# Token-major squares, a rebuilt first block, a paired last value tile and a rebuilt tail in a hybrid encoder kernel

## The diff under test

- Squares: a token-major copy of x is loaded too; ScalarE squares it with an accumulated sum per token; root and reciprocal are 128 by 3; GpSimd stores them to DRAM and loads them back broadcast to all partitions. `x_sum` and the squares' additions are gone.
- Block 0: x and wi arrive in matching contiguous pieces of one or two k-steps, wi's first two from ScalarE's queue; all three value tiles run side by side over k; wf is laid out and split head by head; GpSimd no longer splits. 14 warm-up products stand where 10 did, and v and f of the prefix rotate over five banks.
- Own block: the third value tile has 64 tokens of use; their high and low parts are put side by side as one 128-wide operand, two matmuls a k-step instead of three. Keys and masked scores of that tile are written twice, on both halves.
- Merge: the high part of m is made one step later. Spreading: the matmul reads the factors directly, broadcast, against the identity, without VectorE's `diag`. Tail: the same, and GpSimd multiplies the last two of eight output slices.

```diff
     def prep(b):
-        splits = [("x_split", b, q) for q in range(4)]
-        return ([[("x_square", b, 0)], [], [("x_sum", b, 0), splits[0]], splits[1:3], splits[3:]] if b == OWN ...
+        squares = [("x_square", b, i) for i in range(SUPER[b][1] // P)]
+        if b == OWN:
+            splits = [("x_split", b, q) for q in range(4)]
+            return [[], squares + [("x_rms", b, 0)], splits[:1], splits[1:2], splits[2:3], splits[3:]]
...
+    for k in range(KT):
+        out += [("x_first", 0, k), ("wi_split", 0, k)]
+    out += [("wf_split", 0, 0), ("lower_bound", 0, 0)] + [("x_square", 0, i) for i in range(SUPER[0][1] // P)]
+    out += [("wf_split", 0, 1), ("x_rms", 0, 0), ("wf_split", 0, 2), ("v_first", 0, 0)]
...
-WARM_UP = 10
+WARM_UP = 14
+X_PIECES = [[0], [1], [2, 3], [4, 5], [6, 7]]
+ROTATING = [(0, 1, 2), (0, 1, 2, 5, 6)]
...
     def _(sp):
+        for p in range(2, OPENING_PIECES):
+            load_piece(0, X_PIECES[p], x0_landed[p])
+            load_wi(sp, p)
+        load_wf(0)
+        load_rows(0)
+        for h in range(1, B_HEADS):
+            load_wf(h)
...
     def _(pool):
+        def spread_rms(b):
+            n = SUPER[b][1]
+            pool.wait_ge(rms_made, b + 1)
+            pool.dma_start(rms_rows[b, 0:n].rearrange("(p i) -> p i", p=P), rms[b % 2][:, 0:n // P]
+                         ).then_inc(rms_stored, 16)
...
+            pool.wait_ge(rms_stored, 16 * (b + 1))
+            pool.dma_start(rms_row[b % 2][:, 0:n], rms_rows[b:b + 1, 0:n].broadcast_to([P, n])
+                         ).then_inc(rms_spread[b % 2], 16)
+        for k in range(Y_ON_DVE, KT):
+            pool.tensor_tensor(res[:, k, :], res[:, k, :], y_factors[:], ALU.mult).then_inc(y_made_pool, 1)
...
     def _(act):
             if kind == "x_square":
+                act.activation(x_rows[:, s, :], x_rows[:, s, :], ACT.Square,
+                               accum_out=x_ssq[a % 2][:, s:s + 1]).then_inc(x_squared, 1)
...
             elif kind == "x_split" and a == OWN:
+                act.activation(x_pair[:, k, 0:CHUNK], x_raw[a % 2][:, k, PAIRED], ACT.Copy)
...
             elif kind == "yb":
-                act.wait_ge(branches_added, a + 1)
-                act.activation(m_hi[:, a, :], sig[:, 0, a, :], ACT.Copy).then_inc(merged_high, 1)
+                for j in [a - 1] * (a > 0) + [a] * (a == KT - 1):
+                    act.wait_ge(branches_added, j + 1)
+                    act.activation(m_hi[:, j, :], sig[:, 0, j, :], ACT.Copy).then_inc(merged_high, 1)
...
     def _(dve):
             elif kind == "f" and a < OWN:
+                if s == 0:
+                    dve.wait_ge(rms_spread[a % 2], 16 * (a // 2 + 1))
...
             elif kind == "y_times":
-                link(dve.reciprocal(rs[0:ROW, 0, :], rs[0:ROW, 0, :]))
-                diagonals(0, 0).then_inc(y_diag, 1)
+                dve.reciprocal(rs[0:ROW, 0, :], rs[0:ROW, 0, :]).then_inc(y_factor, 1)
-                for k in range(KT):
+                for k in range(Y_ON_DVE):
...
     def _(pe):
-            if kind == "x_sum":
-                pe.wait_ge(x_summed, a + 1)
-                for i in range(2):
-                    ins = pe.matmul(pb[bs[0]][:, 0:n], ones_r[:], acc_parts[:, i, 0:n], start=(i == 0), stop=(i == 1))
+            if kind == "v_first":
+                for k in range(KT):
+                    pe.wait_ge(x_high, k + 1)
+                    wait_wi_high(pe, k)
+                    for t, b in enumerate(banks):
+                        pe.matmul(pb[b][:], x_hi[0][:, k, t * P:(t + 1) * P], wi_hi[:, k, :], start=(k == 0), stop=False)
+                    pe.wait_ge(x_split, k + 1)
+                    ...
+                    pe.wait_ge(wi_low, k + 1)
+                    ...
...
+                    if (a, s) == (OWN, len(OWN_TILES) - 1):
+                        pe.matmul(pb[bs[0]][:], x_pair[:, k, :], wi_hi[:, k, :], start=(k == 0), stop=False)
+                        ins = pe.matmul(pb[bs[0]][:], x_pair[:, k, :], wi_lo[:, k, :], start=False, stop=(k == KT - 1))
...
+        def spread_out(bank, h):
+            for i in range(ROWS):
+                ins = pe.matmul(pb[bank][:, i * ROW:(i + 1) * ROW], rs[0:ROW, h, i:i + 1].broadcast_to([ROW, P]),
+                                ident[0:ROW, 0:ROW], start=True, stop=True)
```

More of the change, by code:

```diff
@@ L81, in tile_queries @@
     return max(t0 - OWN_COLS.start, 0), t0 + n - OWN_COLS.start
+KEY_TILES = [(i, slice(r, r + n), t0, n) for i, (t0, n) in enumerate(OWN_TILES) for r in range(0, P, n)]
+PAIRED = slice(OWN_TILES[-1][0], TS)
 def chunk_rows(c):
-    return c // 2, slice(CHUNK * (c % 2), CHUNK * (c % 2 + 1))
+    return (c // 2, slice(0, P)) if c == NCH - 1 else (c // 2, slice(CHUNK * (c % 2), CHUNK * (c % 2 + 1)))
 def chunk_cols(c):
@@ L125, with piece_of, x_at @@
 NB = len(BLOCKS)
-Y_PIECES = [slice(0, 1), slice(1, 3), slice(3, 5), slice(5, 7), slice(7, 8)]
-V_FIRST = 6
-WARM_UP = 10
+Y_ON_DVE = 6
+Y_PIECES = [slice(0, 1), slice(1, 3), slice(6, 7), slice(3, 5), slice(7, 8), slice(5, 6)]
+WARM_UP = 14
+X_PIECES = [[0], [1], [2, 3], [4, 5], [6, 7]]
 RING = 5
 AHEAD = 3
-PIECE = [slice(0, 1), slice(1, 2), slice(2, 4), slice(4, 6), slice(6, 8)]
-PIECES = len(PIECE)
+OPENING_PIECES = len(X_PIECES)
+def piece_of(k):
+    return next(p for p, ks in enumerate(X_PIECES) if k in ks)
+def x_at(b, k):
+    return P * KT * sum(n for _, n in SUPER[:b]) + P * k * SUPER[b][1]
 def steps():
@@ L170, in flush @@
                 left, kind = BEHIND[kind]
+                left += int(b == 0 and kind == "key_t")
                 lag.append((0 if (b, h) == (OWN - 1, B_HEADS - 1) else left, kind, b, h))
@@ L178, in steps @@
             out.append(step)
[L179 to L180 removed]
             if step[0] == "v":
                 out.append(("v_out", *step[1:]))
[L183 to L184 removed]
+            if (b, n) == (0, len(v) - 1):
+                out += [("wf_split", 0, 3)] + [s for early in nxt[:3] for s in early if s[0] != "x_square"]
+                nxt = [[s for s in nxt[2] if s[0] == "x_square"]] + nxt[3:]
             flush()
@@ L187, in steps @@
                 lag.append((0, "gates", *step[1:]))
+            if b == 0 and n < len(v):
+                continue
             out += nxt[0] if nxt else []
@@ L338, in program @@
     for i in range(RING):
-        w_hi.append(own(f"w_hi{i}", [P, KT, P], F32R))
+        t, at_pair = sb(f"w_hi{i}", [P, KT, P], F32R)
+        w_hi.append(t)
         t, at = sb(f"w_lo{i}", [P, KT, P], F32R)
@@ L351, in program @@
     kend_tok = [own(f"kend_tok{i}", [P, 3, P]) for i in range(2)]
[L353 to L357, removed]
+    rms_row = [own(f"rms_row{i}", [P, FULL]) for i in range(2)]
+    x_rows = own("x_rows", [P, FULL // P, D_MODEL])
     end_b = top[0]
@@ L368, in program @@
     sq, at_sq = zip(*(sb(f"sq{h}", [P, T]) for h in range(B_HEADS)))
-    diag = [own(f"diag{i}", [P, ROWS, ROW], F32, at_sq[i]) for i in range(2)]
+    y_factors = own("y_factors", [P, T], F32, at_sq[0])
     normed = [own(f"normed{i}", [P, T], F32, at_sq[2 + i]) for i in range(2)]
@@ L391, in program @@
     amask = own("amask", [P, 1])
+    x_ssq = [own(f"x_ssq{i}", [P, FULL // P]) for i in range(2)]
+    rms = [own(f"rms{i}", [P, FULL // P]) for i in range(2)]
+    rms_rows = nc.dram_tensor("rms_rows", (OWN + 1, FULL), F32).ap()
     rmax, nmax, sarg = own("rmax", [P, 2, 4]), own("nmax", [P, 2, 4]), own("sarg", [P, 2, 4])
@@ L455, in wait_split, with in_tiles, rms_in_tiles, wait_wi_high @@
         eng.wait_ge(w_low, u + 1)
[L457 to L470, removed]
+    def in_tiles(v):
+        return v.rearrange("p (i t) -> p i t", t=P)
+    def rms_in_tiles(b):
+        return rms_row[b % 2][:, 0:SUPER[b][1]].rearrange("p (t i) -> p i t", t=P)
+    def wait_wi_high(eng, k):
+        n = sum(high_on_dve(v) == high_on_dve(k) for v in range(k + 1))
+        eng.wait_ge(wi_high_dve if high_on_dve(k) else wi_high_act, n)
+    def high_on_dve(k):
+        return k == 0
+    def x_highs(b, q):
+        return q + 1 if b == 0 else KT + 4 * (b - 1) + q + 1
+    def squares_before(b):
+        return sum(n // P for _, n in SUPER[:b])
+    def load_wi(eng, p):
+        ks = X_PIECES[p]
+        at = P * ks[0] * WIDTH
+        src = w_i[at:at + P * len(ks) * WIDTH].rearrange("(p k c) -> p k c", p=P, k=len(ks))
+        eng.dma_start(wi_raw[:, ks[0]:ks[-1] + 1, :], src).then_inc(wi_landed[p], 16)
     block = ctx.enter_context(nc.Block())
@@ L493, in load_block @@
             sp.dma_start(w_raw[u % RING][:], w[u]).then_inc(w_landed[u % RING], 16)
[L495 to L501, removed]
+        load_piece(0, X_PIECES[0], x0_landed[0])
+        sp.dma_start(gain[:], norm_gain).then_inc(gain_in, 16)
+        sp.dma_start(logit[:], lb_logits).then_inc(logit_in, 16)
+        load_piece(0, X_PIECES[1], x0_landed[1])
+        for p in range(2, OPENING_PIECES):
[5 more added lines that the diff above has]
+            load_wf(h)
         sp.dma_start(ident[:], identity).then_inc(ident_in, 16)
```

(114 more changed lines are left out.)

263 lines of the change are left out of this document (96 added, 167 removed).

## What the kernel has to compute

```python
def rms_norm(x, g):
    y = x * lax.rsqrt(jnp.mean(x * x, axis=-1, keepdims=True) + EPS)
    return y * g

def mixer_inputs(x, pos, norm_g, w_in, lb):
    p = rms_norm(x, norm_g) @ w_in
    aq, ak, av, ag, bq, bfg, bi, bg, ma, mb = split_projection(p)
    f = lb + (1.0 - lb) * sigmoid(bfg)
    rec = (bq, log(f), 1.0 - f, bi)          # queries, decay, keys, values of the recurrence
    ...

def hgrn_chunk_step(S, inp):                 # per head, 64 tokens
    ...
    o = scores_masked(q_dec, k_inv) @ v + q_dec @ S
    S_new = exp(last) * S + k_end.T @ v

def merge_branches(x, attn_o, ag, rec_o, bg, ma, mb, g_norm, w_ba, w_bb, w_o):
    ya = (attn_o * silu(ag)) @ w_ba
    yb = (rms_norm_per_head(rec_o, g_norm) * silu(bg)) @ w_bb
    return x + (sigmoid(ma) * ya + sigmoid(mb) * yb) @ w_o
# y = rms_norm(merged output, final_norm_gain)
```

## Baseline

| What | Value |
|---|---|
| Time of the profiled execution | 427.65 us |
| Its span, core 3, the slowest | 425.8 us |
| Granted TensorE clock, mean of core 3 | 0.957 |
| TensorE busy | 404.1 us, 95% |
| VectorE, ScalarE, GpSimd busy | 290.1, 190.2, 13.6 us |
| Ten warm-up products (20 matmuls), first work of TensorE | 1.95 to 6.58 us |
| Granted clock, 10 to 20, 20 to 30, 30 to 40, 40 to 50 us | 0.83, 0.87, 0.79, 0.94 |
| Granted clock, 110 to 185 us | 1.00 |
| Granted clock, 370 to 390 us | 0.81 |
| TensorE busy in 390 to 395 us | 3.58 us |
| Bytes moved in 10 to 20 us | 325 GB/s |
| TensorE idle before the spread products (L1121), until `normed` was made | 1.2 us in 2 waits |
| TensorE idle after the merge stage, until m_lo was made | 1.4 us |

### Its profile

One profiled execution on the slowest core, in us unless ns is written; L12 is line 12 of the kernel. 1 busy time (PEld: TensorE's weight loads), 2 busy tenths in 40 slices (PEclk: granted clock), 3 DMA queues, 4 the chain that ended last, 5 costly groups with the idle time before them and its releaser, 6 DMA issues.

```text
span 425.8 us, 6714 instructions; the slowest of 8 cores (423.3 to 425.8 us)
## 1 busy us (share of the span) xinstructions
PE 404.1 (95%) x2651; PEld 376.3 (88%) x2651; DVE 290.1 (68%) x541; ACT 190.2 (45%) x342; POOL 13.6 (3%) x14
## 2 busy tenths in 40 slices
PE   5969999999999999999999999979999999998993
PEld 5749988998998998998899999979898989998992
DVE  3797977586276599795145987787865467777454
ACT  3739346525514626431134322635535654433641
POOL 3341000000000000000000000000000000000000
PEclk9878999999999999999999999989999999888987
DMA  6995040030005022003134413423433344554402
GB/s 177 333 288 188 1 150 0 2 80 20 0 2 148 2 73 76 0 2 102 40 104 125 147 52 112 149 100 112 144 113 105 129 140 140 165 180 149 149 2 102
DMA packets 21471, 43.68 MB, mean 103 GB/s; under 512 B 3008, under 2 KB 12480, under 8 KB 21440
## 3 DMA queue, kind: packets, MB, share of 16 engines
q1 hardware_dynamic: 19424, 42.46, 31.1%
q10 hardware_dynamic: 2016, 0.80, 0.7%
HBM read 41.38 MB, written 1.87 MB: 102 GB/s over the span
## 4 chain that ended last, share of the span: by engine, by line
PE 71%; DVE 12%; ACT 8%; issue 6%; DMA 2%; SPq 0%; DVEq 0%; ACTq 0%
PE bank L1109 62%; ACT w_hi L603 4%; PE bank L1197 3%; DMA wi_raw<-in_w_i 2%; DVE w_lo L869 2%; DVE x_lo L852 1%; PE bank L1186 1%; PE bank L1297 1%; ACT probs L747 1%; DVE sig L1066 1%; DVE sig L1063 1%; ACT m_hi L724 1%; PE bank L1293 1%; DVE x_acc L770 1%; DVE x_acc L774 1%
## 5 line engine op out<-in xcount | busy, mean ns | idle before, releaser
L869 DVE TENSOR_TENSOR w_lo<-w_raw,w_hi 128x1024 fp32r<-128x1024 f32 x50 | 61.2, 1225 | 44.4 <-ACT w_hi L603 43.9
L1109 PE MATMUL bank<-x_hi,w_hi 128*128 128x264 f32 (+1 forms) x272 | 81.1, 298 | 0.0
L1109 PE MATMUL bank<-x_lo,w_hi 128*128 128x264 f32 (+1 forms) x272 | 78.4, 288 | 0.0
L1109 PE MATMUL bank<-x_hi,w_lo 128*128 128x264 f32 (+1 forms) x272 | 78.4, 288 | 0.0
L1109 PE MATMUL bank<-x_hi,wf_hi 128*128 128x384 f32 (+2 forms) x192 | 62.9, 328 | 0.0
L1109 PE MATMUL bank<-x_hi,wf_lo 128*128 128x384 f32 (+2 forms) x192 | 62.2, 324 | 0.0
L1109 PE MATMUL bank<-x_lo,wf_hi 128*128 128x384 f32 (+2 forms) x192 | 62.1, 323 | 0.0
L1109 PE MATMUL bank<-wi_hi,x_hi 128*128 128x512 f32 x136 | 56.1, 413 | 3.4 <-DVE wi_lo L865 2.9
L1109 PE MATMUL bank<-wi_lo,x_hi 128*128 128x512 f32 x136 | 54.7, 402 | 0.0
L603 ACT ACTIVATE w_hi<-w_raw 128x1024 fp32r<-128x1024 f32 x50 | 52.5, 1052 | 4.3 <-PE bank L1109 4.3
L1109 PEld LDWEIGHTS bank<-x_hi,w_hi 128*128 128x128 f32 x272 | 51.9, 191 | 1.4 <-issue 0.6
(11 more groups left out here) (200 smaller groups left out, 698.2 us busy)
## 6 DMA issues: line engine op xcount, KB each, us to landing
w_raw<-in_w SPq DMA_DIRECT2D x50, 512.0 KB, 3.6
x_raw<-in_x_t SPq DMA_DIRECT2D x20, 384.0 KB, 6.7
wi_raw<-in_w_i SPq DMA_DIRECT2D x3, 512.0 KB, 11.9
wf_raw<-in_w_f SPq DMA_DIRECT2D x3, 512.0 KB, 12.7
res<-in_x_t SPq DMA_DIRECT2D x1, 1056.0 KB, 7.0
x_raw<-in_x_t SPq DMA_DIRECT2D x4, 256.0 KB, 4.8
out_y<-res SPq DMA_DIRECT2D x3, 264.0 KB, 2.3
wi_raw<-in_w_i SPq DMA_DIRECT2D x2, 256.0 KB, 6.9
```

The source lines that it names most:

```text
L869: dve.tensor_tensor(w_lo[i][:], w_raw[i][:], w_hi[i][:].bitcast(F32), ALU.subtract).then_inc(w_low, 1)
L1109: ins = pe.matmul(out, *pairs[n], start=first and n == 0, stop=last and n == 2)
```

## A guess before measuring

TensorE, 95% busy, was taken to bound the kernel nearly everywhere. Block 0's 8.3 us, sums 1.7, own tile 1.8 less 0.6, spreading 1, merge 0.5 and tail 1.1 gave 13.8, 13 kept: 414.2 us, range 409.5 to 419.5.

## On the chip

The edit cost 1.6% of the run time.

The changed kernel takes 435.02 us (median of ten runs) beside 427.99 us for the kernel before in the same runs: a ratio of 1.0155, interval 1.0132 to 1.0179, so 1.5% slower, where 414.2 us and 3% faster was predicted. All ratios here are of executions in which neither half of the chip ran at a visibly lower clock than the other, so they differ a little from the ratios of the medians.

The account below looks back on a forecast made before the run.

Parts of the forecast that it names:

- TensorE should not starve: Block 0: a k-step needs 2.1 us of TensorE, against 1.4 us of loads and about 1.3 us of splitting.
- The late row: Reciprocals' trip queues behind opening loads, banks fill, TensorE waits some 15 us in block 1: about 429 us; slower 0.03.
- Block 0's own gain: Block 0 would end at 44.7 us, a gain of 8.3 us, the largest term.
- the longer warm-up: Ahead of block 0: fourteen warm-up products would end near 8.4 us.
- the lower clock: Block 0: some 2.5 us added for the lower clock, moving its end from 42.2 to 44.7 us.
- The merge stage: TensorE gapless there at a clock of 0.81, so the later high part saves at most 0.5 us at its exit.
- The tail: Loses the diag (0.43 us) and two of eight multiplications (0.35 us each), 1.1 us in all.
- The own value tile: Own block: eight matmuls fewer for its value tile save 1.8 us.
- the spreading: The spreading waits would save about 1 us.
- the doubled keys and scores: Own block: doubled keys and scores give back 0.6 us.
- The ten removed sum matmuls: After block 0: ten further sum matmuls removed at about 0.17 us each save 1.7 us.
- The reserve for the clock: Of the 13.8 us sum only 13 kept, since a denser TensorE may be granted less clock.

## Review

### Why the prediction was wrong

**The main cause.** The kernel is 1.5% slower because the row of reciprocals now goes through DRAM, by two GpSimd transfers a block (a store and a broadcast load, here called the trip), and comes too late. With that row made by three small matmuls a block instead, and all else of the change left as it is, the kernel takes 412.84 us, 0.9656 of the kernel before (0.9633 to 0.9679); with the trip it is 1.0155, or 1.0137 in the same series of runs. The trip costs some 5%, 21 us; the rest of the change gains 3.4%. Whether the same trip issued from another engine's queue, or another order of VectorE's steps, would have saved a part of it was not run.

**The step that failed: the trip of the reciprocals was given no time in the sum.** The prediction added up TensorE's work, the loads' bytes and the splitting of block 0, and concluded that "TensorE should not starve". Within block 0 that held (its longest wait there was 0.6 us), but the result of block 0's squares, which VectorE needs before it goes on, was priced at nothing. The late row was named as a way to 429 us, with filled banks as its mechanism, and a slower kernel got 3 chances in 100. In the trace the two hops took 9.1 and 11.6 us in block 0, VectorE stood 14.5 us for the row, and behind it in VectorE's list stood the low part of x, for which TensorE waited 12.1 us. It wasn't the banks that filled: it was VectorE's order. This gap is not the whole loss: a second one, ahead of the own block, costs more. The Trainium skill, page "DMA: Bandwidth & Descriptors", section "Anatomy of one DMA — SWDGE (gpsimd) path", puts the fixed part of such a transfer at about 2 us; here the six stores took 5.3 to 11.0 us and the six loads 5.1 to 11.6 us, so the measurement decides. Even the own block's trip, at a quieter time, took 11.2 us for its two hops.

**The second stall was in no rival.** The own block's x is scaled by the row before it is split, so its whole preparation hangs on it. The reciprocals were ready at 176.4 us, the trip ended at 187.8 us, and scaling began at 187.85 us instead of 177.20. With that wait alone taken away (VectorE multiplied by ones there) the kernel took 0.9948 of before; with the one in block 0 alone taken away 1.0025; with all 0.9819. The two effects are nearly additive, and the late one is the larger: the early one only spent what block 0 had just gained.

**The trip also slowed the other loads.** Without any wait for it, but with the trip still made, the kernel took 419.15 us, 6 to 7 us more than with matmuls in its place. In 40 to 50 us the loads moved 154 GB/s there, at a busy share of the DMA engines of 0.72, and 306 GB/s at 0.98 without the trip, and ScalarE stood 15.7 us for token-major rows instead of 3.9. The same contention acts the other way: with the loads behind block 1's x held back until block 0's row had landed, that trip fell from 21 to 11.5 us (and the kernel took 431.25 us, as the loads then came late). The same page, section "SWDGE vs HWDGE vs iDMA", says that the queues of GpSimd and of the others meet in each DMA engine, which takes turns between them; that the two slow each other agrees with it, while the size of the effect is this case's own.

**Block 0's own gain was mis-sized to the low side.** A gain of 8.3 us was predicted for it, ending at 44.7 us; it ended at 40.80, 12.2 us earlier than before. The values began at 6.80 us, not at the 8.4 reckoned for the longer warm-up, and the prediction charged 2.5 us for the lower clock; with work from 1.4 us on and no gap over 0.6 us, the granted clock was 1.00 in each of the first four stretches of 10 us (0.83, 0.87 and 0.79 in 10 to 40 us before). In block 0 of the kernel before, the two stretches at the lower clock (0.43 us a product) came soon after TensorE's two long gaps, from about 10.5 us behind one of 2.65 us and from 29.2 us behind one of 3.62 us. With the gaps they went.

**The merge stage was mis-sized: at most 0.5 us predicted, 2.5 to 5 us measured.** The prediction read "TensorE was gapless at a clock of 0.81" as bound by TensorE. A look at the other cores would have told: every core took 3.47 us for a step, those granted 0.81 and those granted 0.89 or 0.90 alike. The period was that of a loop: ScalarE waited for VectorE's sum, then made the high part of m (0.43 us), then the next weights' high part (0.96), on which VectorE's low part and TensorE's next product hang. With the later high part alone, on the kernel before, the time was 0.9876 (0.9824 to 0.9928), about 5 us less, at a granted clock of 1.00 in that stage, and a step took 2.90 us. In the profile of the changed kernel the stage was granted 0.81 and a step took 3.07 us; from the last weight splits ahead of the stage to its last high part it was 26.4 us instead of 28.9, 2.5 us less. So with the loop gone the clock may count again, which it did not before.

**The tail gained nothing where 1.1 us was predicted.** VectorE's part came out as said: without the 0.43 us diagonal and with six slices instead of eight it is done 4.7 us after the last square of y instead of 5.8. But GpSimd's two slices start only when ScalarE has copied the second bank, which six small matmuls fill together with the first (1.57 us for twelve matmul records, where one wide matmul took 0.82 us for two). They end at 430.4 us, behind VectorE's at 429.9, and the last of now six stores is issued at 431.1 us; before, the last of five went out as VectorE ended. From the last square of y to the end it is 8.6 us instead of 8.4.

**The own value tile did what was said:** its third tile takes 5.0 us instead of 6.8, the 1.8 us predicted. From there to the weight splits ahead of the merge stage it is 152.9 us instead of 154.6: 1.7 us gained, where 1.0 for the spreading less 0.6 for the doubled keys and scores was predicted. The ten removed sum matmuls, 1.7 us in the prediction, can't be found again: from block 1's third value tile to block 4's the changed kernel takes 100.8 us, the kernel before 100.7, with three of the five later sums in that stretch. What ate the 1 us expected of those three was not traced.

**The reserve for the clock wasn't needed where the kernel gained.** The prediction kept back 0.8 us for a denser TensorE. With the row made by matmuls TensorE had no wait over 2.1 us left, and the mean granted clock was 0.990 to 0.994 on the cores of that profile, against 0.98 on most cores of the kernel before in executions beside it. On the first occasion both kernels were granted less, 0.957 before and 0.949 after, and the kernel with the row made by matmuls was not run there.

**That 412.84 us is close to the prediction's sum is luck.** It is 0.6 us from the 413.4 us that the sum gave before the reserve, but the parts don't match. Between the profile of before and that one, block 1's third value tile leaves its bank 8.9 us earlier, block 4's 7.0, the own block's 8.5, the last high part of m comes 16.0 us earlier and the end 14.9. The merge stage and the stretch ahead of it gave more than was said, the prefix behind block 0 and the tail less.

### What to carry to other kernels

A result that changes engine gets a duration in the forecast like any other step, hop by hop, and then the question what stands behind its first use in the waiting engine's list: a value that was ready at 29 us and used at 51 undid 12 us of saved work here. Turning a per-partition column into a row for all partitions took three small matmuls against an identity and a copy by ScalarE, 0.6 and 0.5 us, where the way through DRAM took 11 us at a quieter time and 21 at a busy one. And a stage in which TensorE looks full at a low clock is not shown to be bound by it: if cores with different clocks keep the same period, look for a loop of waits.

### What the runs showed of the hardware

Small GpSimd transfers slowed large ones by far more than their bytes: they were 1.12 MB in the whole run, while beside them the other loads moved 154 GB/s instead of 306 in 40 to 50 us. Of the queues in the changed kernel (packets, MB, share of 16 engines):

```profile
q1 hardware_dynamic: 17616, 50.85, 40.0%
q0 software_dynamic: 560, 1.12, 4.1%
```

That is 0.51 us of one engine's time for each of GpSimd's packets (0.041 x 16 x 433.8 / 560) against 0.16 us for the others, which carry more. Whether the store of 12-byte pieces or the broadcast load does it wasn't tried.

After a gap of 12.1 us TensorE ran at 0.43 us a product, at the lower clock, from 55.8 to 63.4 us with a second wait of 1.4 us in it, and after one of 4.05 us from 204.1 to 210.5 us; one of 0.75 us just before that left it at 0.23 us a product. So the first gap cost, besides its 12 us, about half of the 6.1 us worked at the lower clock, some 3 us by this estimate.
